# A hybrid decoder step on eight cores: new tokens' values in 16 matmuls, first slices issued by two queues, bias tables behind the third memory-key chunk

### Which function is being tuned?

```python
def trunk_layer(h, attn_fn, conv_prev, mem_k, mem_v, lam_init, lw):
    xn = rms_norm(h, n_mix_pre)
    u = xn @ w_in
    q, k, v, ca, cg = jnp.split(u, [512, 1024, 1536, 2048], axis=-1)
    glu = ca * jax.nn.sigmoid(cg)
    att = rms_norm(attn_fn(q, k, v), subln_g) * (1.0 - lam_init)
    conv, conv_state = conv_branch(glu, conv_prev, dw_w, dw_b, ln_g, ln_b)
    merged = jnp.concatenate([att * beta_att, conv * beta_conv], axis=-1)
    h = h + rms_norm(merged @ w_out, n_mix_post)
    h = h + rms_norm(cross_attention(rms_norm(h, n_x_pre), mem_k, mem_v, w_xq, w_xo), n_x_post)
    xf = rms_norm(h, n_ffn_pre)
    h = h + rms_norm((jax.nn.silu(xf @ w_gate) * (xf @ w_up)) @ w_down, n_ffn_post)
    return h, k, v, conv_state

def mem_kv(mem, w_xk, w_xv):              # memory keys and values of the prompt
    return mem @ w_xk, mem @ w_xv

def diff_attention_sample(...):           # 4 new tokens: cached positions and themselves
    w = diff_weights(s, rel_bias(q_pos, k_pos, table), lam)
    return einsum(w[..., :P], v_past) + einsum(w[..., P:], v_new)
```

### What was edited?

It has three parts.

1. *The start.* The four slices of `xk 0` are issued by ScalarE, ahead of its other loads, while SyncE issues the four slices of the memory tokens and goes on with the second chunk. GpSimd's load of the convolution state waits for the last memory slice. The operand of the decode bias is made ahead of `x_low(0)`. On TensorE the tables stand behind the third chunk, in banks 1 and 0, and the wait for both copies stands behind the fourth chunk, ahead of the keys, which use these banks. On VectorE the copies stand behind `x_low(2)`.
2. *The new tokens' values.* A new tile `XD` holds, for each of the 8 activation tiles, the low parts of the four new tokens in columns 0 to 3 and the high parts in 4 to 7; two copies on VectorE make it behind the last `x_low`. The pass b = 8 takes 8 x 2 matmuls: `XD` with the high weights and `XD` with the low ones, 8 rows of result. Rows 0 to 3 are the low parts' share and 4 to 7 the high parts'; both are scaled by the token's factor (the `sel` constant gives it for 8 rows).
3. *Their use.* In the decode attention the weights of the new tokens are doubled (`SDN[:, 4:8]`, a copy on ScalarE), so that 8 rows of `V` are summed by the matmul. For the output GpSimd moves rows 4 to 7 by a DMA onto rows 0 to 3 (`VDL`), waits, adds, waits and stores.

```diff
@@ SyncE: first loads
                 sp.dma_start(MR[:, 2 * j:2 * j + 2, :].rearrange("p k n -> p (k n)"), io["mem"][:, part]).then_inc(mem_in[j], 16)
-                done = mem_in[j] if j < 3 else raw_in[0]
-                sp.dma_start(RAW[0][:, part], io["weights"][0][:, part]).then_inc(done, 16)
@@ ScalarE: ahead of its loads
+            for j in range(4):
+                part = slice(512 * j, 512 * j + 512)
+                done = mem_in[j] if j < 3 else raw_in[0]
+                act.dma_start(RAW[0][:, part], io["weights"][0][:, part]).then_inc(done, 16)
             act.dma_start(VECS[:, :], io["vecs"]).then_inc(vecs_in, 16)
@@ GpSimd
-            pool.dma_start(GLU[:, :, HALO + P:HALO + P + HALO], io["state"]).then_inc(state_in, 16)
             pool.memset(TABR[:, :, :], 0.0).then_inc(memset_ok, 1)
             pool.memset(ONES[:, :], 1.0).then_inc(memset_ok, 1)
             pool.memset(QD[:, :, :], 0.0).then_inc(memset_ok, 1)
-
-            pool.wait_ge(bvec_ok, 1)
+            pool.wait_ge(mem_in[3], 16)
+            pool.dma_start(GLU[:, :, HALO + P:HALO + P + HALO], io["state"]).then_inc(state_in, 16)
+
+            pool.wait_ge(tables_ok, 1)
...
             store(io["v"][0:P], V[:, 7, :])
-            store(io["v"][P:TOK], V[0:DS, 8, :])
+            pool.dma_start(VDL[:, :], V[DS:2 * DS, 8, :]).then_inc(vd_in, 16)
+            pool.wait_ge(vd_in, 16)
+            pool.tensor_tensor(VDL[:, :], VDL[:, :], V[0:DS, 8, :], ALU.add).then_inc(v_ok, 1)
+            pool.wait_ge(v_ok, 10)
+            store(io["v"][P:TOK], VDL[:, :])
@@ VectorE
-            x_low(0)
             dve.memset(TAB[NBUCKET:NBUCKET + 1, :], 1.0).then_inc(tab_ok, 1)
...
                     dve.tensor_copy(rows, TAB[:, :]).then_inc(tab_ok, 1)
+            x_low(0)
...
             x_low(1)
+            x_low(2)
             dve.wait_ge(bvec_done, 1)
-            dve.tensor_copy(BVEC[:, :], PS[0:NH, 4, 0:384]).then_inc(bvec_ok, 1)
+            dve.tensor_copy(BVEC[:, :], PS[0:NH, 1, 0:384]).then_inc(tables_ok, 1)
             dve.wait_ge(dbias_done, 1)
-            dve.tensor_copy(SDB[:, :], PS[:, 3, 0:TOK]).then_inc(dbias_ok, 1)
-            x_low(2)
+            dve.tensor_copy(SDB[:, :], PS[:, 0, 0:TOK]).then_inc(tables_ok, 1)
             split("k", 0)
...
             for k in range(3, KT):
                 x_low(k)
+            dve.wait_ge(x_lo, KT)
+            for m, half in enumerate((XL, XH)):
+                dve.tensor_copy(XD[:, :, DS * m:DS * m + DS], half[:, :, WIN:WIN + DS]).then_inc(x_lo, 1)
             split("k", 1)
@@ TensorE: start
             memory_keys(1)
+            memory_keys(2)
             pe.wait_ge(tab_ok, 9)
             pe.wait_ge(tab_in, 32)
-            pe.matmul(PS[0:NH, 4, 0:384], TAB[:, :], HOT[:, 0:384], start=True, stop=True).then_inc(bvec_done, 1)
+            pe.matmul(PS[0:NH, 1, 0:384], TAB[:, :], HOT[:, 0:384], start=True, stop=True).then_inc(bvec_done, 1)
...
-            pe.wait_ge(dbias_ok, 1)
-            memory_keys(2)
-            pe.wait_ge(bvec_ok, 1)
             memory_keys(3)
+            pe.wait_ge(tables_ok, 2)
+            pe.wait_ge(tables_ok, 1)
             keys(0, range(KT))
@@ TensorE: values
-                rows = P if b < 8 else DS
+                rows = P if b < 8 else 2 * DS
...
+                    else:
+                        pe.matmul(out, XD[:, k, :], hi[:, cols], start=(k == 0), stop=False)
+                        x = pe.matmul(out, XD[:, k, :], lo[:, cols], start=False, stop=(k == KT - 1))
@@ ScalarE: decode attention
+            act.wait_ge(d_exp, 2)
+            copy(SDN[:, DS:2 * DS], SDN[:, 0:DS]).then_inc(d_exp, 1)
@@ TensorE: decode attention
+            pe.wait_ge(d_exp, 3)
+            pe.transpose(PS[0:2 * DS, 3, 0:P], SDN[:, :], IDENT).then_inc(dw_turned, 1)
```

39 lines of the change are left out of this document (21 added, 18 removed).

### What did one profiled run look like?

One profiled execution on the slowest core, in us unless ns is written; L12 is line 12 of the kernel. 1 busy time (PEld: TensorE's weight loads), 2 busy tenths in 40 slices (PEclk: granted clock), 3 DMA queues, 4 the chain that ended last, 5 costly groups with the idle time before them and its releaser, 6 DMA issues.

```text
span 430.9 us, 6631 instructions; the slowest of 8 cores (420.7 to 430.9 us)
## 1 busy us (share of the span) xinstructions
PE 399.9 (93%) x2881; PEld 361.1 (84%) x2881; DVE 176.3 (41%) x402; ACT 100.4 (23%) x178; POOL 48.9 (11%) x55
## 2 busy tenths in 40 slices
PE   1597999999999999999999999889899999999993
PEld 1375899999996888667798989779899999999993
DVE  0008965669559703445511362404831211110204
ACT  1026862020010114642436121231120000020000
POOL 2000000000069950023001000000000000000001
PEclk9878999999999999999999999999999999999999
DMA  6999960520233160278989957407587888888001
GB/s 124 212 350 315 327 248 2 194 100 2 97 109 102 54 191 0 107 309 291 329 309 303 349 190 272 182 11 283 197 294 285 295 287 297 297 297 293 3 0 52
DMA packets 15114, 85.75 MB, mean 199 GB/s; under 512 B 2083, under 2 KB 2743, under 8 KB 6380
## 3 DMA queue, kind: packets, MB, share of 16 engines
q1 hardware_dynamic: 11664, 71.99, 48.6%
q0 software_dynamic: 2896, 12.83, 9.2%
q10 hardware_dynamic: 524, 0.50, 0.5%
HBM read 83.56 MB, written 1.74 MB: 198 GB/s over the span
## 4 chain that ended last, share of the span: by engine, by line
PE 83%; DVE 6%; SPq 4%; DMA 4%; ACT 3%; issue 1%; DVEq 0%
PE PS L1530 18%; PE PS L1544 9%; PE PS L1401 9%; PE PS L1301 5%; PE PS L1188 4%; PE PS L1287 4%; PE PS L1288 4%; PE PS L1289 4%; PE PS L1165 4%; DMA X<-in_x 4%; PE PS L1135 4%; PE PS L1133 4%; PE PS L1134 4%; PE PS L1249 2%; PE PS L1197 2%; SPq L373 1%
## 5 line engine op out<-in xcount | busy, mean ns | idle before, releaser
L1530 PE MATMUL PS<-HX,RAW 128*128 128x132 f32 x704 | 80.4, 277 | 1.8 <-DVE HX L1010 1.6
L1530 PEld LDWEIGHTS PS<-HX,RAW 128*128 128x128 f32 x704 | 79.6, 190 | 2.5 <-issue 1.7
L1401 PE MATMUL PS<-HX,RAW 128*128 128x132 f32 x384 | 44.5, 277 | 1.2 <-DVE HX L994 0.8
L1401 PEld LDWEIGHTS PS<-HX,RAW 128*128 128x128 f32 x384 | 43.7, 190 | 2.1 <-issue 2.0
L1544 PE MATMUL PS<-HID,RAW 128*128 128x132 f32 x352 | 39.8, 276 | 0.0
L1544 PEld LDWEIGHTS PS<-HID,RAW 128*128 128x128 f32 x352 | 39.7, 190 | 0.0
L817 DVE SCALAR_TENSOR_TENSOR CY<-GLU,VECS,CY 128x162 f32<-128x162 f32 x120 | 36.1, 387 | 0.0
L1133 PE MATMUL PS<-XLH,WH 128*128 128x344 f32 x96 | 31.6, 329 | 0.0
L434 POOL DMA_INDIRECT RAW<-in_cache_k,IDX x16 | 30.3, 1895 | 4.9 <-issue 4.9
L1135 PE MATMUL PS<-XLH,WL 128*128 128x344 f32 x96 | 30.8, 321 | 0.0
L1134 PE MATMUL PS<-XLH,WH 128*128 128x344 f32 x96 | 30.8, 321 | 0.0
(11 more groups left out here) (252 smaller groups left out, 498.9 us busy)
## 6 DMA issues: line engine op xcount, KB each, us to landing
RAW<-in_weights SPq DMA_DIRECT2D x62, 1024.0 KB, 6.6
X<-in_x SPq DMA_DIRECT2D x8, 529.0 KB, 19.9
MR<-in_mem SPq DMA_DIRECT2D x4, 256.0 KB, 10.5
RAW<-in_weights SPq DMA_DIRECT2D x4, 256.0 KB, 12.1
CMK<-in_cache_mem_k POOLq DMA_DIRECT2D x1, 1024.0 KB, 23.5
CMV<-in_cache_mem_v POOLq DMA_DIRECT2D x1, 1024.0 KB, 27.2
H<-in_own POOLq DMA_DIRECT2D x1, 528.0 KB, 20.3
BIAST<-bias_rows POOLq DMA_DIRECT2D x1, 512.0 KB, 10.5
```

Of the source, the lines that this page charges most:

```text
L1401: x = pe.matmul(PS[:, (0 if a else 4) + n, 0:TOK], w[:, cols], HX[:, k, :], start=(i % 2 == 0 and j == 0), stop=(i % 2 == 1 and j == 3))
L1530: x = pe.matmul(PS[:, GU_BANK[f % 4] + n, 0:TOK], w[:, cols], HX[:, k, :], start=(k == 0), stop=(k == KT - 1))
```

### How fast was the old version?

| | |
|---|---|
| median of the runs | 433.44 us |
| the profiled execution | 432.74 us |
| its span, from the first to the last instruction of core 0 | 430.9 us |
| TensorE busy | 399.9 us, 93% of the span |
| VectorE, ScalarE, GpSimd busy | 176.3, 100.4, 48.9 us |
| DMA moved | 85.75 MB, mean 199 GB/s |
| chain that ended last | TensorE 83%, VectorE 6%, SyncE's issues 4%, DMA 4%, ScalarE 3% |

### What did the forecast say?

TensorE's chain on the slowest core was taken as the bound. Tables -3.93, value pass -1.85 and start -0.5 sum to -6.28 us, taking the median from 433.44 to 427.2 us, range 424.6 to 430.8.

### Faster or slower?

New time over old: 0.987, so faster.

The changed kernel took 427.99 us, the median of four executions, where the kernel before took 433.58 beside it. The ratio is 0.987 with a 95% interval of 0.983 to 0.990. So the change is faster, by some 5.7 us. Executions in which some cores run at a lower clock throughout, here one of the four (456.4 us), are left out of every ratio, and the median of the other three is 426.8. The prediction of 427.2 lies between the two medians, 0.4 and 0.8 us away. The profiled execution took 426.08 us, 6.66 less than the one before; 426.5 was forecast.

The account below looks back on a forecast made before the run.

Parts of the forecast that it names:

- What bounds the kernel: Whole kernel: TensorE on the slowest core; savings ahead of decode attention come out at the end if VectorE and loads keep up.
- Case (2): First keys: VectorE's low parts end 2 us later, TensorE waits 1.1 us; 428.5 to 429 us, chance 0.08.
- The tables: Memory-key chunks: tables behind the third chunk save 3.93 us, 2.43 of waiting for the copy and 1.50 of clock.
- the forecast's room of 2.4 us: Fourth memory-key chunk: lands at 41.2 us, wanted at 43.65; a start earlier by more than this would wait there.
- The value pass: New tokens' values: eight fewer matmuls of 0.231 us save 1.85 us; joining the halves and later gathers cost nothing.
- The queues: Start: slices on two queues gain 1.0 us, lower clock costs 0.5, net -0.5 us; two queues alone 0 by the skill.
- Wanted only at 85 us: nothing: Start: the convolution state's load, moved behind the memory tiles, is small and wanted only at 85 us; no effect.
- The clock: Second chunk: TensorE idles ahead of it and first matmuls run at half clock, costing 0 to 3.6 us, taken as 0.5.
- (1): Start: queues served in turn put big packets between slices, second chunk starts 2 to 3.8 us later; 430.5 us, chance 0.16.
- (3): Start earlier than taken, the fourth memory-key chunk's landing at 41.2 us is the bound; 425.0 us, chance 0.11.
- (4): Decode values: small DMA lands late and delays the gathers, slower than before; 435.8 us with a 35 us landing, chance 0.04.
- (5): Wait only moves elsewhere with the same length, value pass is bound by something other than its matmuls; 433.4 us, chance 0.03.

Follow-up runs that it names:

- experiment 2: Kernel before, with only the tables moved behind the third memory-key chunk (operand early, copies behind `x_low(2)`): ratio 0.992 (0.990 to 0.995).
- 6: Changed kernel without GpSimd's move, wait and addition for the new tokens' values, storing rows 0 to 3 only: ratio 0.988 (0.980 to 0.996).
- 9: Changed kernel with first chunk and memory tokens in halves, fourth memory-key chunk loaded ahead, GpSimd's addition and store behind the first gather: ratio 0.980.
- 11: Changed kernel with the move of the upper four rows done five times in succession, delaying GpSimd's gathers: 427.98 us in one execution.
- 12: Changed kernel with memory tokens and first chunk in halves, loads in unchanged order, GpSimd's addition and store behind the first gather: 423.49 us, ratio 0.978.
- Experiment 4: Changed kernel with SyncE again issuing the first chunk's slices by turns with the memory tiles: ratio 0.991 (0.988 to 0.994).
- experiment 3: Kernel before, with only the first chunk's four slices issued by ScalarE ahead of its other loads: ratio 1.005 (1.002 to 1.008).
- experiment 10: Changed kernel with first chunk and memory tokens in two halves each, load order unchanged: 423.13 us, ratio 0.976 (0.973 to 0.979).

### Why the prediction came out as it did, point by point

**What bounds the kernel.** Right: all that was saved ahead of the keys came out at the end, and VectorE kept up in the changed kernel. The last low part began at 56.10 on core 0 and ended at 57.4, and was wanted at 48.44 + 7 x 1.41 = 58.3: 0.9 us of room, as forecast, though both came earlier. Case (2) took place on no core that set the time; the keys took 11.28 us on core 0, as before.

**The tables.** Right in mechanism and size: -3.93 forecast, -4.2 alone (experiment 2), -3.8 on core 0 of the full change, and less, -1.9, on core 6, for the lower clock. The 7 us of cover for the copies was enough. The small print was tight: the fourth chunk landed when TensorE was ready for it, and cores with an early start waited up to 2.1 us. Here the forecast's room of 2.4 us was used up by the earlier start.

**The value pass.** Right in its place, -1.83 us on TensorE of every core. (On core 2 ScalarE's first copy of values began 1.6 us late, at 68.46 behind the sums, which cost nothing there.) The step that failed is the one that put all that follows at nothing. I read that the first gather was issued at 184.07 and let "the second then follow 1.3 later". In truth GpSimd waited 7.5 us between them for its slot, a wait that stood in the trace and that I had no row for. Four gathers in a row that start at the decode scores stall VectorE on cores 0 to 3, and the stretch is 0.7 to 1.7 us longer there in this kernel (experiments 6, 9, 11 and 12). The copy on ScalarE, 0.21 us, was hidden. I also said that the first gather would go out 6 to 9 us after the last value copy, while the terms of my own sum give 10.0; it was 10.1.

**The queues.** The term of -0.5 was mis-sized and given to the wrong part. The second chunk came 2.5 us earlier on core 0 and some 2 us earlier over the later cores. Experiment 4 has the same start with one queue, so the queues' own share is 0.3 +- 1.1 us. "Wanted only at 85 us: nothing" of the convolution state's load is the step in doubt: kernels with that load moved start earlier, though its bytes don't explain it and it was not moved alone. That the constants go behind the slices was seen but judged harmless because of the new place of the tables; this was right for the full change and is the whole loss of experiment 3. By the rule of the Trainium skill (DMA: Bandwidth & Descriptors, Issuing engines are not separate DMA queues) the two queues alone are worth 0. The time agrees with it, within 1.1 us. The trace shows more than the time: from 8 to 14 us the later cores moved 168 to 203 GB/s with one queue (before and experiment 4) and 244 to 258 with two. The time to issue was not small here either: the last slice of the first chunk was issued at 11.44 us on core 0 before and at 2.15 after.

**The clock.** Taken as 0.5 us. It was 3.75 - 1.99 = 1.8 us on the last slice's eight matmuls of core 0, where the last two slices had lost (3.78 - 1.99) + (3.01 - 1.99) = 2.8 us before, and 1.9 us more on core 6, in the second chunk. The forecast said that it would be wrong if the second chunk's matmuls ran at half clock; on core 6 they did in part.

**The rivals.** (1) did not come as a later start, but its mechanism can be seen. (The stated range ends at 430.8 and (1) goes on to 431.5, so its top 0.7 us was left out.) Before, the second chunk followed the last slice of the first by 3.5 us (they had landed at 24.0 and 27.5); now by 1.1 (21.4 and 22.5). The slices and the large packets do share the engines, as the Trainium skill (DMA: Bandwidth & Descriptors, Queues, rings and completion order) has it. All came earlier at once, so there was no delay against the kernel before. But the 4.49 us of idle time and the lower clock go back to it, and by the estimate in experiment 10 it is the larger part of what the halves won back. (3) is what cores 1 and 3 show. (4) did not happen, nor with gathers 11 us later still (experiment 11, one execution). (5) did not happen.

Two errors stood against each other: the start gained 2 us more than I took, and 0.8 us of the value pass were given back on core 0. That the time came out at 427 is in part due to this.

### What carries over to other kernels?

Where a stretch is bound by loads, look at GB/s and at when the last piece lands that the engine waits for, and not only at the busy share. Two halves instead of four slices were worth 4 us here, about as much as the tables' move. One of the later cores had moved no more bytes by 14 us, yet its last piece landed at 16.2 us instead of 21.4. Where a wait on a queue is moved, write down the whole row of what is queued behind it, with the pauses: a pause that disappears can make a burst, and here a burst disturbed an engine that has nothing to do with it. And parts of a change that look independent may pay for one another: the queues alone made the kernel slower, because they delayed the tables' loads, for which only the tables' move gives time.
